# The gate multiplication of steps 2 and 6, moved ahead of the SSD output on VectorE

## The diff under test

In steps 2 and 6 of phases 1 to 7 VectorE now calls `gate_mul` directly behind the four `og` instructions, ahead of the SSD output and the state update. The other steps, and phase 8 (which has no recurrence), keep their place. No instruction is added or dropped, and the other engines' programs are as before.

```diff
                                 ins = stt(og[:, hs], b[:, hs], sm[:, 8 + h:9 + h], gt[:, hs], ALU.mult, ALU.mult)
                             ins.then_inc(*ogd.up(c))
+                            if 1 <= p:
+                                gate_mul(p, i)
                             e.wait_ge(*ymm.at(c))
                             e.wait_ge(*xdd.at(c, 1))
                             tt(yx[:, :], bank_of[("y", c)][:, :], yx[:, :], ALU.add).then_inc(*yxd.up(c))
@@
-                    if 1 <= p <= NSC:
+                    if 1 <= p <= NSC and (i % 4 != 2 or p == NSC):
                         gate_mul(p, i)
```

## The computation

```python
proj = rmsnorm(x) @ w_in                  # q k v g a_lr z xbc dt gate_a gate_b
o, S = gla_recurrence(q, k, v, log_a)     # GLA branch, 4 heads
o = rmsnorm(o) * silu(g)                  # "og" in the kernel
y, h = ssd_recurrence(xs, dt, A, B, C)    # SSD branch, 8 heads; h is the state (hT_f)
y = rmsnorm((y + d_skip * xs) * silu(z))  # "yx", then "yg"
merged = sigmoid(gate_a) * (o @ w_br_gla) + sigmoid(gate_b) * (y @ w_br_ssd)
out = x + merged @ w_out                  # then a last rmsnorm
```

## Where the time went without the edit

| | before |
|---|---|
| device time, median of 3 | 674.14 us (672.76 to 716.91) |
| the profiled execution | 675.51 us, span 674.0 us on the slowest core (all cores 665.9 to 674.0) |
| busy TensorE (PE) | 548.1 us, 81% |
| busy VectorE (DVE) | 445.3 us, 66% |
| busy ScalarE (ACT) | 351.0 us, 52% |
| busy GpSimd (POOL) | 170.3 us, 25% |
| chain that ended last | PE 55%, issue 15%, DVE 14%, ACT 8%, POOL 3% |
| `gate_mul` (tg<-tg,pb on DVE) | 64 of 685 ns, 43.8 us |
| tanh (tg<-pb on ACT) | 64 of 593 ns, 37.9 us |

### Profiler output for the unedited kernel

One profiled execution on the slowest core, in us unless ns is written; L12 is line 12 of the kernel. 1 busy time (PEld: TensorE's weight loads), 2 busy tenths in 40 slices (PEclk: granted clock), 3 DMA queues, 4 the chain that ended last, 5 costly groups with the idle time before them and its releaser, 6 DMA issues.

```text
span 674.0 us, 14296 instructions; the slowest of 8 cores (665.9 to 674.0 us)
## 1 busy us (share of the span) xinstructions
PE 548.1 (81%) x4329; PEld 397.4 (59%) x4375; DVE 445.3 (66%) x997; ACT 351.0 (52%) x838; POOL 170.3 (25%) x268
## 2 busy tenths in 40 slices
PE   1558875979499794998799988999598989998994
PEld 1345544867467572776566775678376766665661
DVE  5256663778567884788567885689469866754423
ACT  4566456644546355554655556656655556343221
POOL 7020001533202222022312441054203410222222
PEclk9958895989889796997989997999799999899998
DMA  9999998200114002130014112321211201011301
GB/s 162 175 175 149 170 153 160 54 29 33 48 34 155 29 22 78 49 112 25 21 57 157 33 32 65 114 61 32 79 63 41 87 2 48 17 33 52 126 1 66
DMA packets 30506, 50.50 MB, mean 75 GB/s; under 512 B 5946, under 2 KB 17821, under 8 KB 30432
## 3 DMA queue, kind: packets, MB, share of 16 engines
q0 software_dynamic: 15664, 14.21, 16.3%
q1 hardware_dynamic: 14768, 35.38, 16.2%
HBM read 50.63 MB, written 13.26 MB: 95 GB/s over the span
## 4 chain that ended last, share of the span: by engine, by line
PE 55%; issue 15%; DVE 14%; ACT 8%; POOL 3%; DMA 2%; DVEq 1%; ACTq 0%; POOLq 0%; another core or an unknown queue 0%
PE pb L456 51%; ACT caccs L794 3%; DVE yx L1110 3%; DMA w_in_bf<-w_in 2%; DVE caccs L1118 2%; DVE og L1118 2%; DVE yx L1115 1%; PE pt L479 1%; PE pt L607 1%; POOL mrgT L1556 1%; DVE tg L1118 1%; ACT sqj L794 1%; DVE ebn L1118 1%; DVE smp L1118 1%; ACT ecums L794 1%
## 5 line engine op out<-in xcount | busy, mean ns | idle before, releaser
L456 PE MATMUL pb<-xnT,w_in_bf 128*128 128x256 bf16 (+1 forms) x1728 | 216.8, 279 | 19.4 <-DVE tg L1118 6.7
L456 PEld LDWEIGHTS pb<-xnT,w_in_bf 128*128 128x128 bf16 (+1 forms) x1728 | 169.9, 100 | 56.0 <-issue 26.9
L456 PE MATMUL pb<-w_in_bf,xnT 128*128 128x512 bf16 (+1 forms) x480 | 94.2, 336 | 27.5 <-ACT tg L794 21.4
L1556 POOL TENSOR_TENSOR mrgT<-tg 128x256 bf16<-128x256 f32 x64 | 51.0, 797 | 138.7 <-DVE tg L1118 132.9
L1118 DVE SCALAR_TENSOR_TENSOR caccs<-xbc_raw,prm,caccs 128x256 f32<-128x256 f32 x144 | 62.4, 489 | 31.5 <-ACT caccs L794 31.3
L456 PEld LDWEIGHTS pb<-w_in_bf,xnT 128*128 128x128 bf16 x512 | 41.6, 102 | 66.7 <-issue 35.4
L1118 DVE SCALAR_TENSOR_TENSOR tg<-tg,pb 128x512 f32<-128x512 f32 x64 | 43.8, 685 | 45.8 <-PE pb L456 29.4
L794 ACT ACTIVATE tg<-pb 128x512 f32<-128x512 f32 x64 | 37.9, 593 | 56.7 <-PE pb L456 46.4
L456 PE MATMUL pb<-wout,mrgT 128*128 128x512 bf16 x242 | 59.5, 402 | 4.6 <-POOL mrgT L1556 2.6
L456 PE MATMUL pb<-ogT,wbrg 128*128 128x256 bf16 x256 | 39.6, 279 | 13.4 <-DVE tg L1118 13.4
L456 PEld LDWEIGHTS pb<-wout,mrgT 128*128 128x128 bf16 x256 | 25.7, 103 | 36.3 <-issue 12.9
(11 more groups left out here) (226 smaller groups left out, 1006.8 us busy)
## 6 DMA issues: line engine op xcount, KB each, us to landing
xb<-xp SPq DMA_DIRECT2D x32, 512.0 KB, 4.2
yp<-xb SPq DMA_DIRECT2D x16, 512.0 KB, 2.9
w_in_bf<-w_in POOLq DMA_DIRECT2D x7, 1024.0 KB, 52.6
wout<-w_out POOLq DMA_DIRECT2D x2, 1024.0 KB, 65.3
w_in_bf<-w_in POOLq DMA_DIRECT2D x2, 768.0 KB, 19.3
ebn<-sgla SPq DMA_DIRECT2D x5, 256.0 KB
glas<-ebn SPq DMA_DIRECT2D x5, 256.0 KB
ebn<-sssm SPq DMA_DIRECT2D x5, 256.0 KB
```

Source lines behind the costliest of these rows:

```text
L456: return e.matmul(out, lhsT=lhsT, rhs=rhs, start=start, stop=stop)
L1556: e.tensor_tensor(out=mrgT[:, i, :], in0=tg[:, 0, :], in1=tg[:, 1, :], op=ALU.add).then_inc(*mrg.up(p - 1, i))
```

## Measured

The kernel now needs 2.2% more time.

The changed kernel takes 688.43 us (median of four executions) against 673.45 us (four executions of the kernel before): ratio 1.0218, 95% interval 1.0200 to 1.0237, slower by 15.0 us. The forecast was 675.0 us, range 669.0 to 681.0.

A forecast was written before the change was run, and what follows sets the result against it. TensorE was taken to wait for the gate pipeline around steps 2 and 6 (20.1 us multiplication, 22.0 us tanh). Terms -5.1 + 1.8 + 4.2 = +0.9 us gave 675.0 us, range 669.0 to 681.0.

The forecast's parts named there:

- step 2 of phases 1 to 3: TensorE's 3.53 us idle for the multiplication shrinks, slack absorbs most of both shifts: about 1.7 us gained each, 5.1 us.
- minus side: SSD output one multiplication, about 0.61 us, later, and the next tanh with it: losses of 1.8 us and 4.2 us.
- step 2 of phases 4 to 6: TensorE's v projection already waits for the tanh, so the earlier branch is worth nothing: 0.6 us lost each, 1.8 us.
- Step 6 loses 0.6 us in each of seven phases: Chain through SSD output and norm to the last tanh before the next x part grows 0.6 us each, 4.2 us.
- The strongest way to the other side: VectorE waits for branch matmuls in most of 14 places, recurrence slips 1 us or more each: about 690 us; chance 0.05.

## Afterwards

### Why the prediction was wrong

The forecast was no change (675.0 us): gains in step 2 of phases 1 to 3, small losses elsewhere. Measured: 688.4 us, slower by 2.2% (2.0 to 2.4).

The main cause is the one that the forecast had on its minus side: with the gate multiplication ahead of it, the SSD output is formed some 0.6 us or more later in each of the 14 steps, and from it runs the chain that TensorE ends up waiting for (ScalarE's squares, GpSimd's root, then GpSimd's merge or ScalarE's input norm, then the next tanh, which frees a PSUM bank). TensorE's wait for a tanh rose from 22.0 to 47.9 us, while its wait for the multiplication fell from 20.1 to 4.9 us. With the SSD output put back ahead of the multiplication, and only the state update left behind it, the kernel took 677.6 us against 676.9 us, ratio 1.0003 (0.9982 to 1.0024), and the tanh wait was 22.1 us. With the SSD output put behind the state update and the multiplication left last, it took 692.6 us against 676.9 us, ratio 1.0241 (1.0213 to 1.0269). In all three orders the stretch from step 6 to the next x part grew by what the output had slipped (in phase 3 by 1.40 us for 1.40, by 0.86 for 0.86, and by -0.02 for -0.07), while the multiplication had moved by -1.07, +0.53 and -0.40 us. So neither the state update nor the early multiplication costs by itself.

Step by step, with the measured sizes as the mean of all eight cores, which grew by 14.9 us:

- *In step 2 of phases 1 to 3 the earlier multiplication gains 1.7 us each, 5.1 us.* This step failed in its mechanism: the three stretches from step 2 to step 6 came out 0.1 us longer in sum (on the core read closely 1.0 us shorter). TensorE's projection of v did start 1.69 us earlier in phase 3, but the next wait took it back: 1.41 us for VectorE's masked attention tile. VectorE comes to that tile 15.30 us behind og, before 15.36 (in phases 1 to 3 of three cores 15.3 us, before 14.7 to 15.4): VectorE's own sequence sets the pace there, and its yg waited longer for the root (32.5 against 23.1 us in total). A wait was priced as a gain without asking whether the next producer, VectorE, could keep up.
- *In step 2 of phases 4 to 6 the next tanh is 0.6 us later, 1.8 us lost.* The mechanism was right: +0.6, +1.2 and +1.0 us, 2.9 us. The plain shift is 0.6 us; the rest comes from five of the eight cores, where seven matmuls behind TensorE's longer wait ran in part at the lower clock, in phase 5 or in phase 6. On one of them two short waits of TensorE in phase 5 (1.26 and 0.33 us) became one of 2.34 us, the granted clock of the next 6 us was 0.72 instead of 1.00, and the seven matmuls took 2.19 us instead of 1.67.
- *Step 6 loses 0.6 us in each of seven phases, 4.2 us.* The way through the SSD norm was right, its size was not: 9.8 us, of which 3.9 us behind step 6 of phase 7. Beyond the shift by one multiplication, VectorE waited at the new place for the multiplication's own inputs: 0.71 us for the tanh in phases 3 and 6, 0.40 us in phase 5 for something that the trace does not name, and in phase 7 1.25 us for the branch's matmuls. So the output slipped by 1.40 us in phases 3 and 6 and by 1.95 us in phase 7. In phase 7 the longer wait of TensorE behind it (4.88 against 2.93 us) left it at a granted clock of 0.59, some 2 us more. With step 6 alone moved the kernel lost 1.49%, with step 2 alone 0.94%. With step 2 alone moved the end of phase 7 was 1.4 us longer too, at the lower clock, although nothing was moved in it.
- *Left out of the sum:* 2.2 us between the x part's scan and step 2, of which 0.8 us in phase 4. Their cause is open.
- *The strongest way to the other side: VectorE waits for the branch ahead of the SSD output in most of the 14 places, 690 us.* The time is near the measured one, but that is luck: VectorE waited for the branch's matmuls in two of the 14 places, both in phase 7, and of these the longer one, 2.90 us in step 2, cost 0.2 us. With phase 7 put back the ratio was 1.0179 (1.0152 to 1.0206) instead of 1.0218 (1.0200 to 1.0237); the intervals overlap. The stretch from phase 7's scan to the end went from 125.0 back to 121.6 us.

Open: setting GpSimd's merge ahead of the root brought the tanh forward by 1.1 us in step 2 of phase 5, and the stretches from step 2 to step 6 of phases 4 to 6 fell below those of before (22.8 to 23.7 us against 23.2 to 23.8), but it saved no time in sum (ratio 1.0226, 1.0195 to 1.0256), since yg and the input norm still waited for the root; how the loss divides among these ways was not separated. Why the clock fell behind a wait of some length in one phase and not in another was not found.

### What to carry to other kernels

When an instruction is moved ahead on an engine that takes its work in order, first follow what it pushes back to its last waiter: here 0.6 us and more on the SSD output cost more than 1.9 us gained on the multiplication. A wait that is taken away is worth only what the next producer on the path leaves of it; look one and two waits further before pricing it. And an early instruction brings its own waits with it: check in every phase, the least loaded above all, that its inputs are there when its new place comes.

### What the runs showed of the hardware

The mean granted clock of the slowest core was 0.914 both before and after, and TensorE's busy time on the mean of eight cores 549.6 and 549.8 us, so in sum the clock was no cause. By stretches it did change: the same 6 us of work ran at 1.00 before and at 0.72 (phase 5) and 0.59 (tail) after, each behind a wait that had grown (to 2.34 and 4.88 us), while in step 2 of phase 3 four branch matmuls took 0.60 us instead of 1.01 behind a wait that had shrunk from 3.53 to 1.67 us. A wait of the same length did not always do it: behind 2.34 us in phase 6 the same core stayed at 1.00.

A VectorE instruction that reads what the one directly ahead of it wrote started 0.17 us after that one's end where two instructions of the SSD output, or two of the state update, were put next to each other (13 of 14 places for each in the run with the output first, on core 6).
